# A hybrid decoder step on one core: three stage boundaries handled in two token parts

**Trace summary.** How to read it: one execution, slowest core, us unless ns; L and a number is a source line. 1 busy time by engine, 2 the same in 40 slices (tenths; PEclk the granted TensorE clock), 3 DMA queues, 4 the chain that set the end, 5 groups by cost and what they waited for, 6 DMA issues and landing times.

```text
span 2029.7 us, 35509 instructions
## 1 busy us (share of the span) xinstructions
PE 1906.4 (94%) x13108; PEld 1711.7 (84%) x13108; DVE 1239.6 (61%) x1807; ACT 816.8 (40%) x997; POOL 223.0 (11%) x310
## 2 busy tenths in 40 slices
PE   4999999998999999997999999996599999999994
PEld 3889999996999999986889999995487787888884
DVE  3678667645433233336777676646556557888886
ACT  4232222443322122224323222525355556777774
POOL 3101322100000000002102222100100000000020
PEclk8999999999999999997999999997699999999997
DMA  9742433254333333325624332424457567999994
GB/s 342 249 167 94 136 134 124 99 213 154 104 134 134 112 134 128 118 79 210 240 97 146 133 116 103 153 73 163 171 164 251 190 209 267 367 378 381 383 385 174
DMA packets 146385, 375.95 MB, mean 185 GB/s; under 512 B 9680, under 2 KB 46992, under 8 KB 145792
## 3 DMA queue, kind: packets, MB, share of 16 engines
q1 hardware_dynamic: 119824, 274.61, 39.0%
q0 software_dynamic: 26480, 100.23, 13.6%
HBM read 339.01 MB, written 35.80 MB: 185 GB/s over the span
## 4 chain that ended last, share of the span: by engine, by line
PE 85%; DVE 4%; DMA 4%; issue 4%; ACT 2%; POOL 1%; DVEq 0%; POOLq 0%; ACTq 0%; SPq 0%
PE ps L1977 36%; PE ps L1985 18%; PE ps L2304 15%; PE ps L2325 4%; DMA rawr<-w_gu 2%; PE ps L2020 1%; PE ps L2170 1%; DMA adaw<-w_ada 1%; PE ps L2030 1%; PE ps L1999 1%; PE ps L2172 1%; PE ps L2156 1%; DVE wlr L1810 1%; PE ps L2052 1%; POOL wreg L773 0%
## 5 line engine op out<-in xcount | busy, mean ns | idle before, releaser
L1977 PE MATMUL ps<-h_hi,whi 128*128 128x272 f32 x2304 | 484.4, 292 | 7.1 <-DVE h_lo L1268 7.1
L1977 PE MATMUL ps<-h_lo,whi 128*128 128x272 f32 x2304 | 480.4, 290 | 0.0
L1977 PEld LDWEIGHTS ps<-h_hi,whi 128*128 128x128 f32 x2304 | 365.7, 190 | 38.4 <-ACT whi L817 20.1
L1810 DVE TENSOR_TENSOR wlr<-rawr,whr 128x2048 fp32r<-128x2048 f32 (+1 forms) x162 | 322.0, 1993 | 119.3 <-ACT whr L1073 115.5
L1216 DVE TENSOR_TENSOR wlo<-raw,whi 128x1024 fp32r<-128x1024 f32 (+1 forms) x180 | 226.7, 1260 | 240.9 <-ACT whi L817 239.4
L1977 PEld LDWEIGHTS ps<-h_lo,whi 128*128 128x128 f32 x2304 | 364.2, 189 | 0.0
L817 ACT CAST whi<-raw 128x1024 fp32r<-128x1024 f32 (+1 forms) x180 | 193.6, 1076 | 349.4 <-PE ps L1985 344.1
L1073 ACT CAST whr<-rawr 128x2048 fp32r<-128x2048 f32 (+1 forms) x162 | 269.0, 1668 | 153.6 <-PE ps L2325 85.0
L1985 PE MATMUL ps<-h_hi,wlo 128*128 128x272 f32 x2304 | 311.7, 288 | 0.0
L1985 PEld LDWEIGHTS ps<-h_hi,wlo 128*128 128x128 f32 x2304 | 297.8, 188 | 0.0
L2304 PE MATMUL ps<-whr,hu_hi 128*128 128x512 f32 (+1 forms) x432 | 167.6, 388 | 6.9 <-DVE yu L1874 4.5
(11 more groups left out here) (420 smaller groups left out, 2652.9 us busy)
## 6 DMA issues: line engine op xcount, KB each, us to landing
rawr<-w_gu SPq DMA_DIRECT2D x90, 1024.0 KB, 9.1
adaw<-w_ada POOLq DMA_DIRECT2D x48, 1024.0 KB, 8.8
rawr<-w_dn SPq DMA_DIRECT2D x54, 768.0 KB, 10.0
raw<-w_mix SPq DMA_DIRECT2D x64, 512.0 KB, 3.7
raw<-w_gu SPq DMA_DIRECT2D x44, 512.0 KB, 3.6
raw<-w_out SPq DMA_DIRECT2D x32, 512.0 KB, 3.7
y_rows<-tables POOLq DMA_DIRECT2D x26, 512.0 KB, 2.9
raw<-w_xbc SPq DMA_DIRECT2D x24, 512.0 KB, 4.0
```

Source lines behind the costliest of these rows:

```text
L1810: v.tensor_tensor(ring_group(wlr, g).rearrange("p k s c -> p s k c"), raw_group(g), ring_group(whr, g).bitcast(F32).rearrange("p k s c -> ...
L1977: mm(ps[:, 2 * s + half, 0:HALF], whi[:, s, k * P:(k + 1) * P], a[:, k, half * HALF:(half + 1) * HALF], start=(n < 2), stop=False)
```

**Old kernel.**

| | before |
|---|---|
| median of 3 runs | 2027.22 us (2025.87 to 2030.94) |
| profiled execution | 2031.29 us, span 2029.7 us |
| TensorE busy | 1906.4 us, 94% |
| VectorE busy | 1239.6 us, 61% |
| ScalarE busy | 816.8 us, 40% |
| mean granted TensorE clock | 0.97 |
| first slab pair behind boundary 1 / 2 starts | 507.33 us / 933.07 us |

**Reference program.**

```python
def run_group(x, c, conva, convb, ssm):
    for i in range(DEPTH):                              # DEPTH = 2
        mod = einsum('bd,de->be', silu(c), ada_w[i]) + ada_b[i]
        sh1, sc1, g1, sh2, sc2, g2 = [m[:, None, :] for m in split(mod, 6, axis=-1)]
        h = _rmsnorm(x, norm_pre_mix[i]) * (1.0 + sc1) + sh1
        mix, na, nb, ns = _token_mixer(h, ...)          # projections, short convolutions, chunked SSD, w_out
        x = x + g1 * _rmsnorm(mix, norm_post_mix[i])
        h = _rmsnorm(x, norm_pre_ffn[i]) * (1.0 + sc2) + sh2
        f = _swiglu(h, ...) if i % 2 == 0 else _moe_swiglu(h, ...)
        x = x + g2 * _rmsnorm(f, norm_post_ffn[i])
    return x, new states
```

**Change tried.** Each boundary is done for two token parts, columns 0 to 271 and columns 272 to 543 (the second with the samples). The stage's last pair runs all of part 0 for both slabs before part 1; the squares of part 0 are summed within part 1's matmuls. Then part 0 goes through residual, squares, second factor and `h_hi`/`h_lo`, and only then does part 1's residual start. The next stage's first pair (`opening_pair`) runs part 0 for both slabs, then the second part's sums of squares, then part 1, with all three products of a k together. The last pair and the opening pair wait at their start for both slabs' weights; the opening pair reports both slabs as used at its end. The conditioning pieces at the first boundary are dealt out over four places, and both sets of norm coefficients are made ahead of the boundary. The direct form (coefficient and factor in one VectorE instruction) is used for all k where the f32 rows of `h` are not needed, which was so for two of eight. The first dense part copies its down product into `f` in place of adding it to zeros, and the last results of the experts are fetched under fewer semaphores.

```diff
+            def half_factor(b, opens, half):
+                to = rstd[:, half * HALF:(half + 1) * HALF]
+                act.wait_ge(stat_done, half_norm(b, opens, half))
+                st.step(nc.scalar.activation(to, sums(OPENS[b][opens])[:, half, :], ACT.Ln, scale=1.0 / D, bias=con("eps")))
+                st.settle()
+                nc.scalar.activation(to, to, ACT.Exp, scale=-0.5).then_inc(rstd_ready, 1)
+            def boundary(b, L, nth, shift, src, last, ahead):
+                rows = rows_needed(L, nth)
+                def square(half, k, of):
+                    nc.scalar.activation(sq[:, k, PART_ENDS[half]], of[:, k, PART_ENDS[half]], ACT.Square
+                                         ).then_inc(sq_ready if half else sq_a, 1)
+                def square_x(half, k):
+                    if half:
+                        act.wait_ge(x_ready, (2 * L + nth - 1) * KT + k + 1)
+                    else:
+                        act.wait_ge(x_a, b * KT + k + 1)
+                    square(half, k, x)
+                for s in range(2):
+                    act.wait_ge(half_added, 2 * b + s + 1)
+                    square(0, KT - 2 + s, src)
+                half_factor(b, 0, 0)
+                if ahead:
+                    hi(last + 1, 0, SLAB)
+                for k in range(KT):
+                    if k == KT - 1:
+                        half_factor(b, 0, 1)
+                    square_x(0, k)
+                    if k in REST_AT:
+                        s = REST_AT[k]
+                        act.wait_ge(taken[s], last + 2)
+                        square(1, KT - 2 + s, src)
+                if ahead:
+                    hi(last + 1, 1, SLAB)
+                half_factor(b, 1, 0)
+                if narrow_of(L, nth):
+                    w, _ = narrow_of(L, nth)
+                    nc.scalar.copy(narrow_parts(w)[:, :, 0, :], w.rearrange("p (k n) -> p k n", k=KT)
+                                   ).then_inc(narhi_ready, 1)
+                bias = mod[:, L, shift:shift + KT, 0:1]
+                scaled = {}
+                for half in range(2):
+                    cols = PARTS[half]
+                    made, base, upper_made = (t_ready, (2 * L + nth) * KT, hhi_ready) if half else (t_a, b * KT, hhi_a)
+                    def whole(k):
+                        act.wait_ge(made, base + k + 1)
+                        nc.scalar.activation(h_hi[:, k, cols], sq[:, k, cols], ACT.Identity, bias=bias[:, k]
+                                             ).then_inc(upper_made, 1)
+                    def scale(k):
+                        act.wait_ge(made, base + k + 1)
+                        st.step(nc.scalar.activation(sq[:, k, cols], sq[:, k, cols], ACT.Identity, scale=coef[:, k, 0:1],
+                                                     bias=bias[:, k]))
+                        scaled[k] = st.base + st.n
+                    def upper(k):
+                        act.wait_ge(act_steps, scaled[k])
+                        nc.scalar.copy(h_hi[:, k, cols], sq[:, k, cols]).then_inc(upper_made, 1)
+                    if half:
+                        for k in range(KT):
+                            square_x(1, k)
+                        half_factor(b, 1, 1)
+                    for k in range(KT):
+                        (scale if rows else whole)(k)
+                        if half == 1 and k == 0:
+                            act.wait_ge(smp_ready, 2 * L + nth + 1)
+                            nc.scalar.copy(h_hi[:, :, SEQ:T], smp).then_inc(hhi_ready, 1)
+                        if rows and k:
+                            upper(k - 1)
+                    if rows:
+                        upper(KT - 1)
...
+            def residual(b, half, src, old, beside):
+                cols = PARTS[half]
+                dve.wait_ge(rstd_ready, half_norm(b, 0, half))
+                if half:
+                    times_rstd_samples(src, coef_post)
+                    link(v.tensor_tensor(x[:, :, SEQ:T], smp, old[:, :, SEQ:T], ALU.add))
                 made = []
                 for k in range(KT + 1):
                     if k < KT:
+                        st.step(v.tensor_tensor(sq[:, k, cols], src[:, k, cols], rstd[:, cols], ALU.mult))
                         made.append(st.base + st.n)
                     if k:
                         dve.wait_ge(dve_steps, made[k - 1])
+                        v.scalar_tensor_tensor(x[:, k - 1, cols], sq[:, k - 1, cols], coef_post[:, k - 1, 0:1],
+                                               old[:, k - 1, cols], ALU.mult, ALU.add).then_inc(x_ready if half else x_a, 1)
+                    beside(k)
+            def open_half(b, L, nth, half, shift):
+                cols = PARTS[half]
+                rows = rows_needed(L, nth)
+                base = 2 * L + nth
+                made, upper_made, done = (t_ready, hhi_ready, h_ready) if half else (t_a, hhi_a, h_a)
+                if half:
+                    dve.wait_ge(x_ready, base * KT)
+                else:
+                    dve.wait_ge(x_a, (b + 1) * KT)
+                dve.wait_ge(rstd_ready, half_norm(b, 1, half))
+                def scaled(k):
+                    if rows:
+                        v.tensor_tensor(sq[:, k, cols], x[:, k, cols], rstd[:, cols], ALU.mult).then_inc(made, 1)
+                    else:
+                        v.scalar_tensor_tensor(sq[:, k, cols], x[:, k, cols], coef[:, k, 0:1], rstd[:, cols], ALU.mult,
+                                               ALU.mult).then_inc(made, 1)
+                def lower(k):
+                    if half:
+                        dve.wait_ge(upper_made, base * (KT + 1) + (1 if k == 0 and not rows else k + 2))
+                    else:
+                        dve.wait_ge(upper_made, b * KT + k + 1)
+                    upper = h_hi[:, k, cols].bitcast(F32)
+                    if rows:
+                        v.tensor_tensor(h_lo[:, k, cols], sq[:, k, cols], upper, ALU.subtract).then_inc(done, 1)
+                    else:
+                        v.scalar_tensor_tensor(h_lo[:, k, cols], sq[:, k, cols], mod[:, L, k + shift * KT, 0:1], upper,
+                                               ALU.add, ALU.subtract).then_inc(done, 1)
+                scaled(0)
+                if half:
+                    times_rstd_samples(x)
+                    v.tensor_tensor(by_seq(smp), by_seq(smp), over(mod[:, L, shift * KT:(shift + 1) * KT, 1:NM], TS),
+                                    ALU.add).then_inc(smp_ready, 1)
+                scaled(1)
+                scaled(2)
+                if half:
+                    dve.wait_ge(hhi_ready, base * (KT + 1) + (1 if rows else 2))
+                    link(v.tensor_tensor(h_lo[:, :, SEQ:T], smp, h_hi[:, :, SEQ:T].bitcast(F32), ALU.subtract))
+                for k in range(KT):
+                    if k + 3 < KT:
+                        scaled(k + 3)
+                    lower(k)
+            def boundary(b, L, nth, shift, src, old, last, ahead):
+                def add_part(s, half):
+                    n = KT - 2 + s
+                    if half:
+                        used(last, s)
+                    else:
+                        dve.wait_ge(half_done, 2 * b + s + 1)
+                    cols = PART_ENDS[half]
+                    ins = v.tensor_tensor(src[:, n, cols], src[:, n, cols], ps[:, 2 * s + half, 0:HALF], ALU.add)
+                    ins.then_inc(taken[s] if half else half_added, 1)
+                for s in range(2):
+                    add_part(s, 0)
+                def rest(k):
+                    if k in REST_AT:
+                        add_part(REST_AT[k], 1)
+                residual(b, 0, src, old, rest)
+                if ahead:
+                    for s in range(2):
+                        lo(last + 1, s, SLAB)
+                if narrow_of(L, nth):
+                    w, count = narrow_of(L, nth)
+                    parts = narrow_parts(w)
+                    dve.wait_ge(narhi_ready, count)
+                    v.tensor_tensor(parts[:, :, 1, :], w.rearrange("p (k n) -> p k n", k=KT), parts[:, :, 0, :].bitcast(F32),
+                                    ALU.subtract).then_inc(nar_ready, 1)
+                open_half(b, L, nth, 0, shift)
+                residual(b, 1, src, old, lambda k: None)
+                open_half(b, L, nth, 1, shift)
...
+                coefficients(L, "post_mix", 2, False, coef_post)
+                coefficients(L, "pre_ffn", 4, True)
...
-                residual(L, POST_MIX, "post_mix", 2, x, z, sq)
-                modulate(L, 1, PRE_FFN, "pre_ffn", 3, 4)
+                boundary(2 * L, L, 1, 3, x, z, first["outB"] + KT // 2 - 1, L == 0)
...
+                    add_squares(L, POST_FFN, KT - 3)
+                    dve.wait_ge(ada_out, 3 * L + 4)
+                    coefficients(L, "post_ffn", 5, False, coef_post)
+                    coefficients(L + 1, "pre_mix", 1, True)
```

(136 more changed lines are left out.)

139 lines of the change are left out of this document (54 added, 85 removed).

**Estimate beforehand.** TensorE, busy 94% of the span, was taken to wait at the boundaries for a serial chain through VectorE and ScalarE. Gains of 17.5 us less 6.5 us of new waits gave about 11 us, hence 2016 us, range 2007 to 2025.

**After the run.** The edit hardly moved the run time (+0.48%).

The changed kernel took 2038.82 us (median of 8 runs, 2032.31 to 2041.64) against 2028.5 us for the kernel before, run beside it: a ratio of 1.0048, 95% interval 1.0033 to 1.0064, so some 10 us slower. Run again later beside the experiments it came to 1.0036 (1.0021 to 1.0050). The profiled execution took 2041.64 us, its span is 2040.0 us, and the mean granted clock is 0.969 where it was 0.970.

What follows compares the result with a forecast made beforehand.

Steps and rivals of the forecast that it cites:

- The step that failed: At the boundaries: order hides part 0's sum, factor and most residual under the last pair; gains 6.5, 8 and 3 us.
- The third boundary: Behind the mixer of layer 1, with no pair to overlap: 3 us gained by the order of the parts.
- The size of VectorE's work: At the boundaries: work not removed; a half-column residual step pair takes roughly 0.7 us against 1.27, so fixed cost grows.
- The new waits of the pairs: Last pairs' start and opening pairs' end: both slabs awaited or released together, 1.3 us at five places, 6.5 us lost.
- The named way to the other side: Opening pairs: TensorE idles between parts, low clock covers both halves, their 28 us double, about 2038 us; slower had 0.07.

**Why the prediction was wrong.**

The prediction was 2016 us, between 2007 and 2025, about 11 us faster; the kernel took 2038.82 us against 2028.5 us, some 10 us slower, and 7 us slower when it was run again.

**The main cause is the order of the two parts, above all on VectorE.** The change opens part 0 for the next stage before it does part 1's residual. The opening needs a factor, the factor a sum of squares, and these come from TensorE and ScalarE only after part 0's residual is through. So VectorE, which has all of part 1's residual to do, waits; and when it has done that residual last, it waits again for part 1's factor. In the changed kernel its waits between residual and opening are 5.2, 6.9 and 7.9 us at the three boundaries. With part 1's residual put ahead of part 0's opening on VectorE, and part 1's squares and sums moved ahead with it on ScalarE and TensorE, they fell from 19.9 to 4.9 us, and the kernel went from 1.0036 times the time before to 0.9945, 18.5 us. From profile to profile the three boundaries became 4.7, 6.5 and 6.9 us shorter. The shorter waits make up some 15 us of that. What the rest is stays open: the granted clock over the three boundaries was 1.00, 0.96 and 0.82 where it had been 0.97, 0.93 and 0.78, and no run separates the clock, or the three engines' share in the edit, from the rest.

**The step that failed** was the sentence that order is what the change gains, with part 0's sum and factor hidden under the last pair, and with 6.5, 8 and 3 us for the three boundaries. I had halves of h at 9 and 25 us behind the last slab. They came at 11.4 and 28.9 us at the first boundary and at 10.2 and 29.2 us at the second: part 1 was later than all of h had been (25.1 and 26.2 us). The prediction named the overlap of the parts but no wait of VectorE between them, and so put these waits at nothing. But each part's sum of squares of x is a burst of some 4 us on TensorE once its squares are there, and part 0's stands in TensorE's program behind the closing sums of part 1, which wait for the last pair's end. With part 0's sums alone moved ahead, the kernel took 1.0017 times the time before, 4 us less than the changed kernel, and the waits were 15.2 us. The early start of part 0 was not worth its price: in the faster order the opening pairs begin 19.8 and 15.7 us behind the last pair, for both parts in one piece.

**The third boundary** was put at 3 us faster, and it is 7 us slower (55.5 to 62.5 us), about the whole loss: with it alone put back to the whole form, the kernel took 0.9999 of the time before. Three pieces make up the 7 us. VectorE began its residual 4.3 us earlier, counted from the end of the last slab ahead of the last pair; from there to the last `h_lo` it took 37.8 us in place of 28.2, of which 4.0 us are more work and the rest more waiting; and the way from there to the router's counts took 1.7 us more. No projection pair stands behind this boundary for an early part 0 to run under, so the 4.3 us were all that the halves brought there, and the second hole and the added work cost more.

**The size of VectorE's work** was judged rightly, in that it does not fall. A residual step pair was put at roughly 0.7 us for half the columns and took 0.76 us (1.27 us for 512 columns before); at the third boundary VectorE's busy time rose from 23.6 to 27.6 us. The Trainium skill, in "VectorE: DVE Perf Modes", section "The TRN2 errata — SBUF-src ops pay a fixed extra latency per instruction", says that operations of VectorE and ScalarE that read from SBUF are slowed by a fixed cost for each instruction; the trace agrees, with 0.43 us for 272 columns where 512 take 0.68 us. But this was not what decided: with both residuals first and the waits of the pairs mended, the kernel took 0.9904 of the time before with the third boundary in parts and 0.9911 with it whole, with overlapping intervals; with part 0's sums moved ahead as well, it took 0.9919 and 0.9918. There the added work and the earlier start come out even.

**The new waits of the pairs** were put at 1.3 us in five places, 6.5 us. The profile shows four of them, 5.8 us: 1.41, 1.73 and 1.41 us ahead of the last pairs and 1.29 us behind the first opening pair; none was seen behind the second. So the size was about right. What they cost is less sure. With the last pair waiting slab by slab the kernel took 1.0011 times the time before, 5 us less than the changed kernel, though one profile shows only 2.4 us less at the three boundaries; with the opening pair releasing its slabs one after the other it took 1.0026, 2 us less, which the intervals do not tell from nothing.

**The named way to the other side** gave 2038 us, close to what was measured, but by another mechanism: the low clock over both halves of both opening pairs. (The 2038 us are 17.5 us gained against 28 us lost, and so leave out the 6.5 us of the new waits.) Parts of the opening pairs did run at the lower level of 1.2 GHz (0.76 and 0.83 granted in two stretches of the second boundary). Yet over the second boundary's whole stretch the granted clock was 0.90 after and 0.85 before, over the first's 0.97 in both. At the third it was 0.82 before and 0.81 after, and there part 1's eight sums took 5.6 us with 0.69 granted, against 3.8 us at full clock at the second boundary; so some 2 us of the third boundary's loss may be the clock's, as an estimate from these two rows. The clock does not explain the rest, and the number was right by chance.

The idea was sound and the order wrong. With both residuals first and the two waits of the pairs mended, the same two-part boundaries took 2011.28 us, 0.9904 of the time before (0.9888 to 0.9919): 4, 12 and 0 us less at the three boundaries by one profile each.

**What to carry to other kernels.**

When a serial chain over several engines is cut into two parts, write each engine's program so that the other part's work stands where the first part's would make it wait: finish a step for both parts before the next step needs another engine's answer. Count, for every engine, the waits between its pieces and not only its busy time: at the third boundary the halves made two waits of one, and here the same instructions in another order were worth 18.5 us. Look at each place by itself, too: the third boundary, with no matmuls to run under an early half, was in no run here clearly faster in halves than whole.

**What the runs showed of the hardware.**

The sums of squares with a matrix of ones are f32 matmuls, and dear for their size: a part's eight show as 16 records of 272 columns, some 0.24 us apart at full granted clock, and took 3.8 to 4.4 us there and 5.6 us where 0.69 was granted. Eight matmuls of split operands with the same 272 columns took 1.17 us in the first boundary's last pair.

The value of an edit seems to have changed its sign with the order around it. Putting part 0's sums ahead gained 4 us where VectorE was to open part 0 next, and cost 4 us where it was to do part 1's residual next. Both are differences of ratios with intervals some 0.0010 to 0.0015 to each side, so neither is far clear of noise; the waits of VectorE moved the same way, from 19.9 to 15.2 us in the first case and from 4.9 to 7.3 us in the second.

Code that is the same did not take the same time in each profile. In the first profile of the changed kernel the granted clock fell to 0.50 and 0.76 in two stretches of 4 us, at 1048 to 1052 and 1052 to 1056 us, where the mixer of layer 1 begins its chunk products; the kernel before had 1.00 there, and so had the second profile of the changed kernel. From the low products of the slab ahead to the second slab behind, 17.9 us passed in place of 16.0, though the change does not touch that place.
